# Value weights loaded as f32, and the last six tiles of norm 1 transposed by transfers

**Profile.** The page is one execution under the profiler, slowest core; times in us unless marked ns, Lnnn a source line. Parts: engine busy times, 40 slices in busy tenths (PEclk is TensorE's granted clock), DMA queues, the critical chain, the costliest instruction groups (busy, mean ns, idle before and its releaser), DMA issues.

```text
span 1060.4 us, 18972 instructions; the slowest of 8 cores (1055.2 to 1060.4 us)
## 1 busy us (share of the span) xinstructions
PE 974.0 (92%) x6375; PEld 545.7 (51%) x6452; DVE 586.5 (55%) x1044; ACT 448.5 (42%) x883; POOL 281.6 (27%) x428
## 2 busy tenths in 40 slices
PE   0199998998999899999999999999999999999996
PEld 0154554555555444444444444444888444445886
DVE  5584458456355558657787744544346443343336
ACT  0472876867786455534446111111572111111221
POOL 0241436427257710011011111110333111110123
PEclk9999999999999999999999999999999999999999
DMA  8996070520152263499684199996596687780446
GB/s 278 284 240 57 11 104 11 76 41 14 47 65 37 46 90 60 70 226 250 141 216 83 20 140 141 143 144 80 76 114 132 121 106 100 99 108 3 56 56 160
DMA packets 151408, 112.51 MB, mean 106 GB/s; under 512 B 63504, under 2 KB 136464, under 8 KB 151312
## 3 DMA queue, kind: packets, MB, share of 16 engines
q0 software_dynamic: 105264, 48.24, 38.6%
q1 hardware_dynamic: 45952, 62.78, 20.9%
q10 hardware_dynamic: 96, 0.26, 0.1%
HBM read 140.62 MB, written 8.39 MB: 141 GB/s over the span
## 4 chain that ended last, share of the span: by engine, by line
PE 79%; DMA 6%; DVE 4%; issue 4%; ACT 3%; POOL 2%; SPq 0%; DVEq 0%; POOLq 0%; ACTq 0%
PE ps L643 14%; PE ps L647 14%; PE ps L660 11%; PE ps L623 5%; PE ps L596 5%; PE ps L467 4%; PE ps L520 4%; PE ps L550 4%; PE ps L474 4%; PE ps L422 3%; PE ps L498 3%; PE ps L611 3%; DMA mem<-w_in 2%; PE ps L482 2%; PE ps L576 2%
## 5 line engine op out<-in xcount | busy, mean ns | idle before, releaser
L643 PE MATMUL ps<-mem 128*128 128x512 bf16 x691 | 165.0, 379 | 0.8
L647 PE MATMUL ps<-mem 128*128 128x512 bf16 x688 | 164.8, 379 | 0.8
L828 ACT ACTIVATE mem<-ps 128x512 f32<-128x512 f32 x88 | 52.5, 597 | 258.4 <-PE ps L643 253.8
L660 PE MATMUL ps<-mem 128*128 128x256 bf16 x1408 | 154.3, 273 | 3.9 <-DVE mem L1167 2.1
L725 ACT ACTIVATE mem<-ps 128x1024 bf16<-128x1024 f32 (+1 forms) x144 | 136.5, 975 | 44.0 <-PE ps L498 43.8
L660 PEld LDWEIGHTS ps<-mem 128*128 128x128 bf16 x1408 | 137.5, 98 | 21.1 <-issue 5.3
L1161 DVE SCALAR_TENSOR_TENSOR mem<-mem,ps 128x512 f32<-128x512 f32 x88 | 60.5, 687 | 135.5 <-ACT mem L828 135.3
L647 PEld LDWEIGHTS ps<-mem 128*128 128x128 bf16 x704 | 68.9, 98 | 83.0
L643 PEld LDWEIGHTS ps<-mem 128*128 128x128 bf16 x704 | 68.8, 98 | 82.7 <-issue 0.6
L520 PEld LDWEIGHTS ps<-mem 128*128 128x128 bf16 x1088 | 71.8, 98 | 48.6 <-issue 20.7
L520 PE MATMUL ps<-mem 128*128 128x129 bf16 x1088 | 84.9, 220 | 10.1 <-DVE mem L968 7.1
(11 more groups left out here) (123 smaller groups left out, 1325.5 us busy)
## 6 DMA issues: line engine op xcount, KB each, us to landing
mem<-w_ffn_in POOLq DMA_DIRECT2D x44, 512.0 KB, 9.1
mem<-x SPq DMA_DIRECT2D x32, 512.0 KB, 10.0
mem<-w_adaT SPq DMA_DIRECT2D x32, 512.0 KB, 6.3
mem<-w_adaT SPq DMA_DIRECT2D x8, 1024.0 KB, 17.8
mem<-w_in POOLq DMA_DIRECT2D x32, 256.0 KB, 8.2
out<-mem SPq DMA_DIRECT2D x62, 128.0 KB, 2.2
mem<-w_ffn_out POOLq DMA_DIRECT2D x16, 384.0 KB, 10.9
mem<-w_ffn_out POOLq DMA_DIRECT2D x16, 320.0 KB, 9.9
```

The costliest lines, as they stand in the source:

```text
L643: I = e.matmul(bank(ba), lhsT=w[:, kc, fi * 128:(fi + 1) * 128], rhs=H2T[:, kc, sl], start=(kc == 0), stop=(kc == 7))
L647: I = e.matmul(bank(bu), lhsT=w[:, kc, 256 + fi * 128:256 + (fi + 1) * 128], rhs=H2T[:, kc, sl], start=(kc == 0), stop=(kc == 7))
L660: I = e.matmul(bank(b)[:, 0:256], lhsT=ACTT[f][:, t * 128:(t + 1) * 128], rhs=WO[k % 2][:, f, :], start=(f == 0), stop=(f == NF - 1))
```

**Old kernel.**

| what | value |
|---|---|
| time, median of 3 | 1061.53 us (1060.89 to 1063.17) |
| profiled execution, its own time | 1061.89 us |
| its span (slowest core) | 1060.4 us (cores 1055.2 to 1060.4) |
| TensorE busy | 974.0 us, 92% of the span |
| VectorE / ScalarE / GpSimd busy | 586.5 / 448.5 / 281.6 us |
| granted TensorE clock, mean by core | 0.997 to 0.999 |
| chain that ended last | TensorE 79%, transfers 6%, VectorE 4%, issue 4%, ScalarE 3% |

**Computes.**

```python
ada = c_act @ w_ada[l] + b_ada[l]
sh1, sc1, gt1, sh2, sc2, gt2 = [a[:, None, :] for a in jnp.split(ada, 6, axis=-1)]

h = rmsnorm(x, norm1_g[l]) * (1.0 + sc1) + sh1
proj = h @ w_in[l]
q, k, v, glu, gates = jnp.split(
    proj, np.cumsum([Q_COLS, K_COLS, V_COLS, GLU_COLS]).tolist(), axis=-1)
...
a = diff_attention(q, k, v, lam, rel_bias)
```

**Patch.** The value weights are loaded as f32 by SyncE in four pieces (`WVF`, in the space that the values take later), two ahead of and two behind the last piece of `w_adaT`, and ScalarE copies them as bf16 into `WIN[1]`; x tile 2 moves behind them. Tiles 10 to 15 of norm 1 are no longer transposed on TensorE: SyncE issues transposing transfers from `xs1` to `HT`, and ScalarE and VectorE apply scale and shift in place. TensorE's order after value 9 becomes queries and keys chunk 0, chunk 1, values 10 to 13, chunk 2, values 14 and 15, chunk 3, and VectorE's evictions follow the same order. Squares and scalings are issued somewhat further ahead, and head 0's weights are issued after the root of tile 7 instead of 9.

```diff
--- before.py
+++ after.py
@@ -202,6 +202,8 @@
         d_wa = [sig("d_wa%d" % i) for i in range(8)]
         d_wb = [sig("d_wb%d" % i) for i in range(3)]
         d_win = [sig("d_win%d" % i) for i in range(2)]
+        d_t1 = [sig("d_t1%d" % i) for i in range(4)]
+        d_wv = [sig("d_wv%d" % i) for i in range(4)]
         d_ug = [sig("d_ug%d" % i) for i in range(2)]
         d_u2 = [sig("d_u2%d" % i) for i in range(4)]
         d_wg = [sig("d_wg%d" % i) for i in range(4)]
@@ -221,7 +223,7 @@
         pe_conv, pe_ln = sig("pe_conv"), sig("pe_ln")
         pe_gate, pe_wout, pe_ff1, pe_ff2 = sig("pe_gate"), sig("pe_wout"), sig("pe_ff1"), sig("pe_ff2")
 
-        ac_c, ac_ss, ac_ht = sig("ac_c"), sig("ac_ss"), sig("ac_ht")
+        ac_c, ac_ss, ac_ht, ac_wv = sig("ac_c"), sig("ac_ss"), sig("ac_ht"), sig("ac_wv")
         ac_lam, ac_eb, ac_glu, ac_p, ac_o = sig("ac_lam"), sig("ac_eb"), sig("ac_glu"), sig("ac_p"), sig("ac_o")
         ac_sq, ac_ant, ac_xs = sig("ac_sq"), sig("ac_ant"), sig("ac_xs")
         ac_ln, ac_var, ac_gate, ac_ff = sig("ac_ln"), sig("ac_var"), sig("ac_gate"), sig("ac_ff")
@@ -317,6 +319,7 @@
         WADA = ([V(o_ACC + i * 8192, F32, 2, 1024) for i in range(4)] + [V(o_QK + i * 8192, F32, 2, 1024) for i in range(2)]
                 + [V(o_TMP + i * 8192, F32, 2, 1024) for i in range(2)])
         th_c = V(o_V, F32, 1024)
+        WVF = V(o_V, F32, 8, 512)
         lamr = V(o_TMP + 16 * KB, F32, 256)
         lamt = V(o_TMP + 17 * KB, F32, 128)
         junk_a = V(o_WB, BF16, 1024)
@@ -395,6 +398,13 @@
             return (gt2bc, wadc[0], wadc[1])[i % 3] if i < 40 else gt2bc
 
 
+        NPT = 10
+        SQ_AT = ((4, 5), (6, 7), (8, 9, 10), (11, 12, 13), (14, 15), (), (), ())
+        XS_AT = ((2, 3), (4, 5), (6, 7), (8, 9, 10, 11), (12, 13), (14, 15), (), ())
+        VQ = [('v', t) for t in range(10)] + [('q', 0), ('q', 1)] + [('v', t) for t in range(10, 14)]
+        VQ += [('q', 2), ('v', 14), ('v', 15), ('q', 3)]
+
+
         LN_AT = {5 + i * 5 // 4: i for i in range(18)}
         GT_AT = {9: 1, 11: 2}
         GT_F = {19: 3, 20: 4}
@@ -417,14 +427,14 @@
                 claim(b, dv_v, t)
                 q.wait_ge(ac_ht, ac_ht.at(1, t // 2))
                 q.wait_ge(dv_ht, dv_ht.at(1, t // 2))
-                q.wait_ge(d_win[1], d_win[1].at('v'))
                 for kc in range(8):
+                    q.wait_ge(ac_wv, ac_wv.at(kc // 2))
                     I = e.matmul(bank(b), lhsT=HT[:, kc, t * 128:(t + 1) * 128], rhs=WIN[1][:, kc, :],
                                  start=(kc == 0), stop=(kc == 7))
                 I.then_inc(pe_v.sem, pe_v.up(t))
 
             q.wait_ge(dv_set, dv_set.at('ident'))
-            for pr in range(8):
+            for pr in range(NPT // 2):
                 ba, bd = banks.ring('t1', pr, 0), banks.ring('t1', pr, 1)
                 claim(ba, ac_ht, 1, pr)
                 claim(bd, dv_ht, 1, pr)
@@ -439,8 +449,8 @@
                 if pr >= 1:
                     values(2 * pr - 2)
                     values(2 * pr - 1)
-            values(14)
-            values(15)
+            values(NPT - 2)
+            values(NPT - 1)
 
             def unit_part(unit, half):
 
@@ -449,6 +459,9 @@
                     b = banks.ring(*unit)
                     if kind == 'Q':
                         claim(b, dv_q, *unit[1:])
+                        if st == 0:
+                            q.wait_ge(ac_ht, ac_ht.at(1, 2 * unit[3] + 1))
+                            q.wait_ge(dv_ht, dv_ht.at(1, 2 * unit[3] + 1))
                         q.wait_ge(d_win[st % 2], d_win[st % 2].at(st))
                     elif kind == 'G' and unit[3] == 3:
                         claim(b, ac_glu, st, unit[2])
@@ -523,10 +536,13 @@
                 I.then_inc(pe_av.sem, pe_av.up(g))
 
 
-            for c in range(4):
-                for w in range(2):
-                    unit_part(('Q', 0, w, c), 0)
-                    unit_part(('Q', 0, w, c), 1)
+            for what, i in VQ[NPT:]:
+                if what == 'v':
+                    values(i)
+                else:
+                    for w in range(2):
+                        unit_part(('Q', 0, w, i), 0)
+                        unit_part(('Q', 0, w, i), 1)
             banks.first, banks.of = 6, 2
             q.wait_ge(dv_v, dv_v.at(15))
             q.wait_ge(po_set, po_set.at('VA'))
@@ -676,21 +692,31 @@
                              accum_out=ssA[:, t:t + 1]).then_inc(ac_ss.sem, ac_ss.up(1, t))
 
             def norm1_ev(pr):
-                q.wait_ge(pe_tr, pe_tr.at(1, 2 * pr + 1))
+                if 2 * pr < NPT:
+                    q.wait_ge(pe_tr, pe_tr.at(1, 2 * pr + 1))
+                    pb = bank_bf(at_bank('t1', pr, 0)).rearrange("p (a b) -> p a b", b=256)
+                else:
+                    for t in (2 * pr, 2 * pr + 1):
+                        q.wait_ge(d_t1[t % 4], d_t1[t % 4].at(t))
                 q.wait_ge(dv_set, dv_set.at('A1'))
-                pb = bank_bf(at_bank('t1', pr, 0)).rearrange("p (a b) -> p a b", b=256)
                 for kc in range(4):
-                    I = e.activation(out=HT[:, kc, pr * 256:(pr + 1) * 256], in_=pb[:, kc, :], func=AF.Identity,
+                    hp = HT[:, kc, pr * 256:(pr + 1) * 256]
+                    I = e.activation(out=hp, in_=pb[:, kc, :] if 2 * pr < NPT else hp, func=AF.Identity,
                                      bias=S1t[:, kc:kc + 1], scale=A1[:, kc:kc + 1])
                 I.then_inc(ac_ht.sem, ac_ht.up(1, pr))
 
-            for t in range(4):
-                square1(t)
+            square1(0)
+            square1(1)
+            for i in range(4):
+                q.wait_ge(d_wv[i], d_wv[i].at())
+                e.copy(out=WIN[1][:, 2 * i:2 * i + 2, :], in_=WVF[:, 2 * i:2 * i + 2, :]).then_inc(
+                    ac_wv.sem, ac_wv.up(i))
+            square1(2)
+            square1(3)
             for pr in range(8):
                 norm1_ev(pr)
-                if pr < 6:
-                    square1(2 * pr + 4)
-                    square1(2 * pr + 5)
+                for t in SQ_AT[pr]:
+                    square1(t)
             q.wait_ge(d_bias, d_bias.at())
             q.wait_ge(dv_set, dv_set.at('b31'))
             for h in range(NH):
@@ -875,17 +901,24 @@
 
             def norm1_xs(t):
                 q.wait_ge(po_rs, po_rs.at(1, t))
-                if t >= 4:
+                if t >= NPT + 4:
+                    q.wait_ge(d_t1[t % 4], d_t1[t % 4].at(t - 4))
+                elif t >= 4:
                     q.wait_ge(pe_tr, pe_tr.at(1, t - 4))
                 e.tensor_scalar(out=xs1[t % 4], in0=XR[t % 8], scalar1=rsA[:, t:t + 1], scalar2=None,
                                 op0=ALU.mult).then_inc(dv_xs.sem, dv_xs.up(t))
 
             def norm1_ev(pr):
-                q.wait_ge(pe_tr, pe_tr.at(1, 2 * pr + 1))
+                if 2 * pr < NPT:
+                    q.wait_ge(pe_tr, pe_tr.at(1, 2 * pr + 1))
+                    pb = bank_bf(at_bank('t1', pr, 1)).rearrange("p (a b) -> p a b", b=256)
+                else:
+                    for t in (2 * pr, 2 * pr + 1):
+                        q.wait_ge(d_t1[t % 4], d_t1[t % 4].at(t))
                 q.wait_ge(dv_set, dv_set.at('A1'))
-                pb = bank_bf(at_bank('t1', pr, 1)).rearrange("p (a b) -> p a b", b=256)
                 for kc in range(4, 8):
-                    I = e.tensor_scalar(out=HT[:, kc, pr * 256:(pr + 1) * 256], in0=pb[:, kc - 4, :],
+                    hp = HT[:, kc, pr * 256:(pr + 1) * 256]
+                    I = e.tensor_scalar(out=hp, in0=pb[:, kc - 4, :] if 2 * pr < NPT else hp,
                                         scalar1=A1[:, kc:kc + 1], scalar2=S1t[:, kc:kc + 1],
                                         op0=ALU.mult, op1=ALU.add)
                 I.then_inc(dv_ht.sem, dv_ht.up(1, pr))
@@ -914,16 +947,33 @@
             q.wait_ge(dv_step, dv_step.n)
             e.scalar_tensor_tensor(out=A1, in0=ada[:, 8:16], scalar=1.0, in1=n1g, op0=ALU.add,
                                    op1=ALU.mult).then_inc(dv_set.sem, dv_set.up('A1'))
+            def q_ev(st, w, c):
+                q.wait_ge(pe_q, pe_q.at(st, w, c))
+                if st >= 2:
+                    q.wait_ge(pe_s, pe_s.at(36 * (st - 1) - 1))
+                dst = KT[st % 2] if w else QT[st % 2]
+                e.tensor_copy(out=dst[:, c * 512:(c + 1) * 512], in_=bank(at_bank('Q', st, w, c))).then_inc(
+                    dv_q.sem, dv_q.up(st, w, c))
+
+            todo = list(VQ)
+
+            def vq_ev(n):
+
+                for what, i in todo[:n]:
+                    if what == 'v':
+                        value_ev(i)
+                    else:
+                        for w in range(2):
+                            q_ev(0, w, i)
+                del todo[:n]
+
             for pr in range(8):
                 norm1_ev(pr)
-                if pr < 7:
-                    norm1_xs(2 * pr + 2)
-                    norm1_xs(2 * pr + 3)
```

(48 more changed lines are left out.)

**After the run.** Change in run time: +0.95%.

The change makes the kernel slower. Executions of before and after on the same chip, six each, gave 1062.15 and 1072.93 us in the median; the ratio is 1.0095 with a 95% interval of 1.0083 to 1.0106. Some executions here and in the experiments were disturbed by slower cores of one die; ratios leave them out, and where too few are left the others are quoted singly. The spans of the eight cores have a median of 1068.4 us, against 1057.5 before.

The account below looks back on a forecast made before the run. TensorE was taken to bound the front from 51.6 us on, after the value weights' cast transfer, and attention after it. Gains of 8.3 us less 0.5 and 2 gave about 6 us: 1055.5 us, range 1051.5 to 1060.

Parts of the forecast that it names:

- Values start 5.6 us earlier: Front of the kernel: without the wait for the cast transfer, values start at about 46 instead of 51.6 us.
- The sum for x tile 3: Plain queue: about 7.5 MB moved by 26 us, 5 MB more bring x tile 3 at about 42 to 43 us.
- Three transpose groups less on TensorE, 2.7 us: TensorE in the front: six tiles lose their transposes, three groups of 0.89 us, a gain of 2.7 us.
- The lambda chain behind the last eviction, 0.5 us: End of the front: the lambda chain now comes after the last eviction, a cost of about 0.5 us.
- A stall of 2 us for head 0's weights: TensorE before head 0's queries: weights wanted at about 71 us land at 71 to 75, costing an estimated 2 us.
- The one way to end slower that the prediction named: Head 0's weights crawl, landing near 81 us, and TensorE restarts at its slow pace: 1064 us; slower had 0.07.
- The transposing transfers done 10 us before values 14 and 15 need them: Late values in the front: the transposing transfers end some 10 us before values 14 and 15 need them.

**Why the prediction was wrong.**

Forecast was 1055.5 us, 6 us faster: 5.6 for an earlier start of the values and 2.7 for transposes, less 0.5 for a later lambda chain and 2 for a stall. Measured was 1% slower, outside the range. The main cause of the measured outcome: the new order makes TensorE want head 0's weights near 73 us instead of 84 to 87, while other transfers behind the x tiles share the transfer engines with the loads that bring and cast these weights, so that they land only at 80 to 85 us. TensorE stands still for 5.7 to 12.8 us (by core) and begins again at the half clock. With the tables and two later ada rows held back until those weights had landed, and TensorE making the transposes, the wait fell from 9.65 to 0.75 us and the time from 1% over the kernel before to 1060.88 and 1061.74 us, level with it. In the changed kernel itself the same hold, which there keeps back the tables and the transposing transfers, cut the wait to 1.5 us at most; which of the two kinds delays the weights more was not separated. This wait is about half of what the front loses: with nothing to wait for there (head 0's queries multiplied with the value weights, one execution), the first score gained 4 of its 8.4 us, and TensorE then waited 2.0 to 4.9 us for tiles 10 and 11, whose transposing transfers are late in the same full queues.

Point by point:

- **Values start 5.6 us earlier: this step failed.** It had x tile 3 at 42 to 43 us and the values at 46. The value weights did come early, the last piece at 43.9 us instead of 51.5. But they came in the plain queue ahead of x tiles 2 and 3, which were then squared from 45.7 and 46.95 us; and the step left out that scaling and transposing of the second pair stand before the first value on TensorE. Values started at 51.3 us, against 51.6. TensorE's timeline before says how little there was to win: it had been idle for this transfer for only 1.49 us (0.8 to 2.6 by core), right behind the transposes of the second pair:

```profile
51.60 6.31 PE L422 MATMUL ps<-mem 128*128 128x512 bf16 x16 [1.49 <-DMA mem<-w_in]
```

The sum for x tile 3 was short as well. By 26 us the trace before has moved 7.20 MB, not 7.5, and the transfers issued up to tile 3 come to 13.3 MB, not 12.5. An estimate from these: the 6.1 MB left, at the 318 GB/s measured from 26 to 46 us after the change, take until 45 us. With the value weights' part alone the kernel took 0.9986 (0.9973 to 0.9999) of the time before: once the wait that ended last was removed, the next one, for the x tiles in the same full queues, ended at the same time.

- **Three transpose groups less on TensorE, 2.7 us: true as work, worth nothing here.** With each core's wait and the slow matmuls behind it taken off, the first score would have come near 98.4 us in the median instead of 100.45, 2 us earlier (an estimate); it came at 108.85.
- **The lambda chain behind the last eviction, 0.5 us: small, as forecast.** ScalarE's first step on the scores starts 0.64 us after the first score, against 0.44 before.
- **A stall of 2 us for head 0's weights: mis-sized, and this term set the sign.** The weights were forecast at 71 to 75 us from the longest landing time of such loads before, 16.6 us. That time belonged to loads issued from 64 us on, and was carried over to loads that the forecast put at 54 to 57 us and that were issued at 57 to 60; these ran beside the last x tiles, then the tables and the transposing transfers, and took up to 25.3 us, so that the earlier issue was eaten up almost whole (the last landed near 83.5 us before and at 81.4 after, on the profiled cores). The wait was 8.1 us on the profiled core, and the half clock behind it cost 2.7 us more. The one way to end slower that the prediction named (weights near 81 us, TensorE slow behind the stall, 1064 us; 0.07 for slower) is what happened, and larger.
- **The transposing transfers done 10 us before values 14 and 15 need them: true as put, but the wrong tiles were looked at.** The last pair had landed by 86.3 us, 15 us ahead of value 14 at 101.5; without the 10.8 us of wait and slow matmuls the margin would have been about 4. Values 10 and 11 want their tiles first. With the queries put behind all values, TensorE waited 7.2 to 12.1 us for tile 10; with the weights given the way, 2.4 to 3.6 us, though there the transposing transfers had been held back too. This second lateness hides behind the first.
- **What comes after the front.** The first score is 8.4 us later, the end 10.9. The 2.5 us between were not forecast. Seven of the eight cores show one or two short falls of the granted clock during attention (3.4 us each at 0.50, near 180, 350 and 365 us) that no core showed before. All kernels run here with transposing transfers have such falls; of the three without, two have none and the one with the value weights' part alone has one each on five cores, near 175 us. Why they come was not settled.

That it is the company and not the moment of issue that sets the landing here is shown by two runs: with the weights issued 7.5 us earlier they still landed only at about 83.4 us, after up to 30.6; with the tables and ada rows held back and TensorE transposing, they landed 14.4 us after issue at the most. What makes casting loads of this form give way is less clear. The profile of the first 130 us before counts (queue, kind: packets, MB, share of 16 engines):

```profile
q1 hardware_dynamic: 6352, 19.71, 47.4%
q0 software_dynamic: 9360, 3.15, 24.5%
```

The first queue carries the plain transfers, the second the casting ones. The packets of a plain megabyte took 3.1 us of all engines (0.474 x 130 / 19.71), those of a cast megabyte 10.1 (0.245 x 130 / 3.15), with 337 bytes in a packet on average against 3.1 KB; these times include what packets in flight beside each other cost one another. The Trainium skill, "DMA: Bandwidth & Descriptors", section "Queues, rings and completion order", says that each engine goes round the queues that have work and drains a whole packet of one, typically 9 to 17 descriptors, before it switches. If the packets counted above are those that take turns, by that rule a queue of small packets gets few bytes for as long as another has large ones. The landing times here (30.6, 24.1 and 14.4 us with more or less beside them) would fit; that the counted packets are those of the rule, or that packets take turns at all, no run here shows.

**What to carry to other kernels.**

When work is moved forward in an engine's order, ask of each of its inputs when it can be there, and take that from how full the transfer engines are until then, not from the issue time nor from a landing time measured in a quieter stretch. Where the transfer engines are full up to some moment (here 78 to 84 us, by core, before the change), an input that is wanted ahead of it is in doubt, and other transfers may have to wait for it: here issuing it earlier brought nothing, while holding back tables that nobody needed yet took the weights' wait away. And when the last of several waits is removed, look for the ones that end just before it: here the x tiles were due within the same few microseconds, and TensorE's idle time for the removed wait was 1.49 us, not the 5.6 that were counted on.

**What the runs showed of the hardware.**

- Small loads that cast on the way (256 KB each) can be issued 7.5 us earlier and land no earlier while other transfers keep the engines full: about 83.4 us instead of 81.4 on the profiled cores.
- Beside other traffic the transposing transfers of 128 x 1024 bf16 took 3.2 to 11.1 us from issue to landing on the profiled core after the change, with a median of 7.2; issued after head 0's weights had landed they had a median of 3.3.
- The granted clock fell to 0.50, that is 1.2 GHz, in a wait of 8 us. Shorter waits were not clear-cut: with head 0's queries multiplied with the value weights, so that they had nothing to wait for, three cores that waited 2.0 to 2.6 us ahead of value 10 kept the full clock and five that waited 4.4 to 4.9 us lost it for a part; with the tables and the transposing transfers held back until the weights had landed, a core that waited 2.4 us lost it and one that waited 3.6 us kept it.
- In the kernel before, the first 13 value matmuls on core 0 followed each other every 427 ns and the later ones every 216 ns; the clock's records of that core begin only at the change, at 57.1 us, so the 1.00 that the profile gives for the time before is not a measured one.
